# Latent scores split into a 64-row and a 32-row product, the projection's last tile reordered, and routing begun before the meeting

## What was changed

The latent keys are kept as two tiles: 64 rows a head, two heads one above the other in 128 partitions, and 32 rotary rows, shared by the heads, in four copies in 128 partitions. The queries are laid out to match. `scores_mla` computes a pair of heads at once, at steps 2 and 4, in place of `scores` of one head at steps 2, 3, 4 and 5. For the last tile of phase 1 `up_kv` goes ahead of chunk 1, and `turn_mla` between the two halves of chunk 2. DVE signals the meeting before phase 3 and goes on with the routing, and waits for the others only ahead of the slot columns. The first slot numbers are read before the second one-hot is made, and the first gate product is issued before the second gathered tile is turned. The gains of the latent norms come in two small loads of their own.

```diff
@@ TensorE, phase 1
-            def project(c, odd):
+            def project(c, odd, rows=range(KD)):
...
             def turn_mla():
                 pe.wait_ge(s.mla_normed, mln.next())
-                for c, bank, full, src in ((ta, PA, s.ta_full, qc), (tb, PB, s.tb_full, kc)):
+                for c, bank, full, src, parts in ((ta, PA, s.ta_full, qc, 4), (tb, PB, s.tb_full, kc, 3)):
                     pe.wait_ge(c.sem, c.next())
-                    for h in range(MH):
-                        t = pe.transpose(bank[0:MQ, h * P:(h + 1) * P], src[:, h, :], ident)
+                    for j in range(parts):
+                        t = pe.transpose(bank[:, j * P:(j + 1) * P], src[:, j * P:(j + 1) * P], ident)
                     t.then_inc(full, 1)
...
-                    project(1, odd)
-                    up_kv()
-                    if not last:
+                    if last:
+                        up_kv()
+                        project(1, odd)
+                        project(2, odd, range(KD // 2))
+                        turn_mla()
+                        project(2, odd, range(KD // 2, KD))
+                    else:
+                        project(1, odd)
+                        up_kv()
                         turn_x()
-                    project(2, odd)
-                    turn_mla()
+                        project(2, odd)
+                        turn_mla()
@@ TensorE, phase 2
+            def scores_mla(q, pair):
+
+                free_scores(2 * pair + 9, expd.k, biased.k)
+                at = HALF + pair * P
+                for half in range(2):
+                    ks = slice(half * HALF, (half + 1) * HALF)
+                    for h in range(2):
+                        r = slice(NOPE * h, NOPE * h + NOPE)
+                        pe.matmul(S[h][:, ks], q[r, at:at + P], knT[r, pair, ks], start=True, stop=False)
+                at += 2 * P
+                for h in range(2):
+                    for half in range(2):
+                        ks = slice(half * HALF, (half + 1) * HALF)
+                        r = slice((2 * h + half) * ROPE, (2 * h + half + 1) * ROPE)
+                        t = pe.matmul(S[h][:, ks], q[r, at:at + P], krT[r, ks], start=False, stop=True,
+                                      tile_position=((2 * h + half) * ROPE, 0))
+                    t.then_inc(s.scores_ready, 1)
...
-                        if u <= 5:
+                        if u < 2:
                             scores(q, u + 2)
+                        if u in (2, 4):
+                            scores_mla(q, u // 2 - 1)
@@ TensorE, phase 3
                 slot_ids(0, 2, 0)
-                turn_rows(1)
...
-                        gate_up(t, g, r, int(not (last and p == 5)))
+                        gate_up(t, g, r, int(not (first and p == 0 or last and p == 5)))
+                        if first and p == 0:
+                            turn_rows(1)
@@ loads
+        def load_small(sp, layer):
+            sp.dma_start(cur[:, :], small[layer]).then_inc(s.cur_loaded, 16)
+            with nc.allow_non_contiguous_dma(reason="two columns of 64 gains"):
+                for h in range(2):
+                    sp.dma_start(gqk[h * NOPE:(h + 1) * NOPE, :],
+                                 small[layer, 0:NOPE, C_MQG:C_MKG + 1]).then_inc(s.cur_loaded, 16)
@@ ACT, phase 1
                     keep_latents()
-                    keep_projected(i, ORDER[1:4])
-                    if not last:
+                    if last:
+                        keep_projected(i, ORDER[1:3])
+                        roots(12)
+                        keep_projected(i, ORDER[3:4])
+                        keep_mla(i - 1)
+                        roots(NSTAT)
+                        keep_projected(i, ORDER[4:])
+                    else:
...
@@ DVE, routing
                 do(dve.tensor_tensor(gates[:, 1, :], gates[:, 0, :], r8[:, 5, :], ALU.mult))
 
+                dve.wait_ge(s.phase_done, phase.next(5))
+                steady(dve)
                 c4 = cols.rearrange("p t (e c) -> p t e c", c=2)
...
             def phase3():
-                route()
                 dve.wait_ge(s.iota_loaded, iol.next())
                 onehot(0, 0, 0)
+                slot_ids(0, 0)
                 onehot(0, 1, 1)
-                slot_ids(0, 0)
                 slot_ids(1, 1)
...
                 phase2()
-                barrier(dve, phase)
+                steady(dve)
+                dve.drain().then_inc(s.phase_done, 1)
+                route()
                 phase3()
```

More of the change, by code:

```diff
@@ L399, in program @@
         kT = L.take(DH, SEQ)
-        kmT = L.take(MH, SEQ)
+        knT = L.take(MH // 2, SEQ)
+        krT = L.take(SEQ)
+        L.at += SEQ
         V = L.take(NT, DH * DV)
@@ L412, in program @@
         mj = L.take(MH * MQ + MH * P)
-        qc, kc = L.take(MH, MQ), L.take(MH, MQ)
+        qc, kc = L.take(MH * P), L.take(3 * P)
         latT = L.take(3, P)
-        rt, rt2 = L.take(MH, ROPE), L.take(MH, ROPE)
+        rt, rt2 = (flat(qreg, 7 * SEQ + i * MH * ROPE, (MH, ROPE)) for i in range(2))
         qout = L.take(2 * HALF)
         wuq, wukv = L.take(2, MH * MQ), L.take(MH * P)
+        qcn, kcn = (a[:, 0:MH * NOPE].rearrange("p (h d) -> p h d", h=MH) for a in (qc, kc))
+        qcr = qc[:, MH * NOPE:MH * P].rearrange("p (h a r) -> p h a r", h=MH, a=2)
+        kcr = kc[:, MH * NOPE:3 * P].rearrange("p (g r) -> p g r", g=4)
         rope = L.take(4 * NT, ROPE).rearrange("p (a t) r -> p a t r", a=4)
@@ L438, in program @@
         cf = sb("cf", [P, DH])
+        gqk = sb("gqk", [P, 2])
         slot = [wreg[:, 0:SLOT], wreg[:, SLOT:2 * SLOT], qreg[:, 0:SLOT], qreg[:, SLOT:2 * SLOT],
@@ L456, in program @@
         eids = L.take(2 * len(PASSES), 2).bitcast(U32)
+        mb = work[:, L.at:L.at + P].bitcast(BF16).rearrange("p (t e) -> p t e", t=NT)
+        L.at += P
         OH = work[:, L.at:L.at + NT * P].bitcast(BF16).rearrange("p (r t s) -> p r t s", r=2, t=NT)
@@ L460, in program @@
         L.at += NT * NE
-        mb = work[:, L.at:L.at + P].bitcast(BF16).rearrange("p (t e) -> p t e", t=NT)
-        L.at += P
         assert L.at <= WORK, L.at
@@ L706, in turn_x @@
                     t.then_inc(full, 1)
-            def project(c, odd):
+            def project(c, odd, rows=range(KD)):
                 c0, w = CHUNKS[c]
-                pe.wait_ge(s.proj_kept, kept.next())
-                for k in range(KD):
+                if rows[0] == 0:
+                    pe.wait_ge(s.proj_kept, kept.next())
+                for k in rows:
                     t = pe.matmul(PS[:, c * HALF:c * HALF + w], hT1[odd][:, k, :], win[:, k, c0:c0 + w],
                                   start=(k == 0), stop=(k == KD - 1))
-                t.then_inc(s.proj_full, 1)
+                if rows[-1] == KD - 1:
+                    t.then_inc(s.proj_full, 1)
             def project_first():
@@ L829, in scores @@
                         ks = slice(half * HALF, (half + 1) * HALF)
[L830 to L836, removed]
+                        r = slice(64 * (m % 2), 64 * (m % 2) + 64)
+                        t = pe.matmul(S[m % 2][:, ks], q[r, u * P:(u + 1) * P], kT[r, u, ks],
+                                      start=True, stop=True)
+                    t.then_inc(s.scores_ready, 1)
[14 more added lines that the diff above has]
+                                      tile_position=((2 * h + half) * ROPE, 0))
                     t.then_inc(s.scores_ready, 1)
@@ L1056, in phase3 @@
                 idr.next()
-            pe.wait_ge(s.consts_loaded, 22)
+            pe.wait_ge(s.consts_loaded, 21)
             with pe.Fori(0, DEPTH) as layer:
@@ L1124, in keep_mla @@
                 act.wait_ge(s.ta_full, ta.next())
-                scaled(qout[0:MQ, HALF:2 * HALF], PA[0:MQ, :], der[0:MQ, MQS:MQS + 1]).then_inc(s.ta_free, 1)
+                scaled(qout[:, HALF:HALF + 2 * P], PA[:, 0:2 * P], der[:, MQS:MQS + 1])
+                scaled(qout[:, HALF + 2 * P:2 * HALF], PA[:, 2 * P:4 * P], MQ ** -0.5).then_inc(s.ta_free, 1)
                 act.wait_ge(s.ta_free, mine.next() + 1)
@@ L1147, in body @@
                     keep_latents()
-                    keep_projected(i, ORDER[1:4])
-                    if not last:
+                    if last:
[6 more added lines that the diff above has]
+                    else:
+                        keep_projected(i, ORDER[1:4])
                         keep_x(1 - odd)
[L1151 to L1154, removed]
+                        roots(12)
+                        keep_projected(i, ORDER[4:])
+                        keep_mla(i - 1)
+                        roots(NSTAT)
                 with n.loop(act, "p1", 0, NT // 2 - 1) as j:
@@ L1263, in _ @@
             act.sem_inc(s.ya_ready, 1)
-            act.wait_ge(s.consts_loaded, 22)
+            act.wait_ge(s.consts_loaded, 21)
             with act.Fori(0, DEPTH) as layer:
@@ L1285, in _ @@
```

(28 more changed lines are left out.)

## What the kernel has to compute

```python
for l in range(DEPTH):                                   # DEPTH = 2
    proj = rms_norm(x, norm1_g[l]) @ w_in[l]              # 1024 x 2144
    dq, dk, dv, cq, ckv, kr, pu = split(proj)
    # differential attention: 4 heads, two score maps each, 64 wide, ALiBi bias, values 128 wide
    # latent attention: 4 heads
    q  = (rms_norm(cq)  @ w_uq).reshape(b, s, 4, 64 + 32)
    kv = (rms_norm(ckv) @ w_ukv).reshape(b, s, 4, 64 + 64)
    q_nope, q_rope = rms_norm(q[..., :64]), rotate(rms_norm(q[..., 64:]))
    k_nope, k_rope = rms_norm(kv[..., :64]), rotate(rms_norm(kr))   # k_rope: one for all heads
    sc = (einsum('bqhd,bkhd->bhqk', q_nope, k_nope)
          + einsum('bqhr,bkr->bhqk', q_rope, k_rope)) * 96 ** -0.5
    o_mla = softmax(sc) @ kv[..., 64:]
    x = x + concat([o_diff, o_mla, o_pool]) @ w_out[l]
    # experts: top group of 4, then top 2 of its 8 experts; SwiGLU, 1024 -> 256 -> 1024
    x = x + hier_moe(rms_norm(x, norm2_g[l]))
```

## Baseline

| what | value |
| --- | --- |
| time, median of 3 | 2203.16 us |
| profiled execution | 2202.58 us, span 2200.8 us |
| TensorE busy | 2001.4 us (91%) |
| DVE busy | 1102.1 us (50%) |
| ACT busy | 543.5 us (25%) |
| GpSimd busy | 226.2 us (10%) |
| granted TensorE clock, mean | 0.965 |
| HBM traffic | 175 GB/s over the span |

### Profiler output for the unedited kernel

One profiled execution on the slowest core, in us unless ns is written; L12 is line 12 of the kernel. 1 busy time (PEld: TensorE's weight loads), 2 busy tenths in 40 slices (PEclk: granted clock), 3 DMA queues, 4 the chain that ended last, 5 costly groups with the idle time before them and its releaser, 6 DMA issues.

```text
span 2200.8 us, 35090 instructions
## 1 busy us (share of the span) xinstructions
PE 2001.4 (91%) x12392; PEld 1063.3 (48%) x12392; DVE 1102.1 (50%) x2291; ACT 543.5 (25%) x1010; POOL 226.2 (10%) x311
## 2 busy tenths in 40 slices
PE   5999988999999779999699999799999996999992
PEld 3555545666666533333155555456666663333330
DVE  3545556666666442323135554666666664323224
ACT  0212123343444211111111111334444441111110
POOL 0000001111111111111000000011111111112110
PEclk9999999999999989999899999899999997999996
DMA  6011031311121479999721210332111116999986
GB/s 246 39 38 56 21 134 49 116 58 57 65 68 48 178 293 403 383 405 393 290 98 73 91 62 19 125 125 76 58 57 57 57 56 261 361 396 396 390 342 265
DMA packets 90488, 368.97 MB, mean 168 GB/s; under 512 B 14208, under 2 KB 15488, under 8 KB 71936
## 3 DMA queue, kind: packets, MB, share of 16 engines
q1 hardware_dynamic: 71936, 312.47, 37.2%
q0 software_dynamic: 13824, 33.58, 3.9%
q10 hardware_dynamic: 4608, 21.37, 2.4%
HBM read 321.23 MB, written 62.91 MB: 175 GB/s over the span
## 4 chain that ended last, share of the span: by engine, by line
PE 70%; issue 11%; DMA 8%; DVE 8%; ACT 1%; POOL 1%; SPq 0%; DVEq 0%; POOLq 0%; ACTq 0%
PE PS L712 17%; PE PS L1006 11%; PE PS L904 9%; DMA work<-h_dram,work 6%; PE PS L1022 6%; PE PS L832 5%; PE PS L854 3%; PE PS L722 3%; PE PS L835 3%; PE PS L867 2%; PE PB L845 2%; PE PA L845 1%; DVE work L1512 1%; DMA qreg<-y_dram 1%; PE PA L995 1%
## 5 line engine op out<-in xcount | busy, mean ns | idle before, releaser
L1006 PE MATMUL PS<-wreg,work 128*32 128x512 f32 x1920 | 284.5, 596 | 0.0
L1307 DVE COPY work<-PB 128x512 f32<-128x512 f32 (+1 forms) x232 | 157.2, 678 | 245.5 <-PE PB L769 103.1
L712 PE MATMUL PS<-wreg 128*128 128x512 f32 (+2 forms) x640 | 237.9, 525 | 1.8 <-ACT wreg L1098 1.8
L904 PE MATMUL PS<-wreg,work 128*128 128x512 f32 x512 | 227.5, 598 | 0.7
L1006 PE MATMUL PS<-qreg,work 128*32 128x512 f32 x1152 | 227.7, 597 | 0.0
L1512 DVE CUSTOM_DVE_ANT_0 work<-PS,wreg 128x1024 f32<-128x1024 f32 x128 | 152.5, 1220 | 94.5 <-PE PS L832 94.3
L1167 ACT ACTIVATE work<-work,mn 128x1024 f32<-128x1024 f32 x128 | 146.8, 1148 | 183.7 <-DVE mn L1512 181.8
L712 PE MATMUL PS<-wreg,work 128*128 128x512 f32 (+2 forms) x480 | 178.3, 524 | 0.0
L712 PEld LDWEIGHTS PS<-wreg 128*128 128x128 f32 x640 | 118.6, 190 | 102.7 <-issue 88.0
L1006 PEld LDWEIGHTS PS<-wreg,work 128*32 128x32 f32 x1920 | 75.4, 110 | 174.1 <-issue 169.4
L1735 DVE TENSOR_TENSOR work<-work,PS 128x256 f32<-128x256 f32 x48 | 20.2, 421 | 269.9 <-ACT work L1241 269.9
(11 more groups left out here) (213 smaller groups left out, 2777.9 us busy)
## 6 DMA issues: line engine op xcount, KB each, us to landing
wreg<-in_w_gate SPq DMA_DIRECT2D x40, 1024.0 KB, 7.8
wreg<-in_w_up SPq DMA_DIRECT2D x40, 1024.0 KB, 11.4
wreg<-in_w_down SPq DMA_DIRECT2D x40, 1024.0 KB, 12.8
qreg<-in_w_gate SPq DMA_DIRECT2D x24, 1024.0 KB, 6.5
qreg<-in_w_up SPq DMA_DIRECT2D x24, 1024.0 KB, 9.0
qreg<-in_w_down SPq DMA_DIRECT2D x24, 1024.0 KB, 13.3
out<-work SPq DMA_DIRECT2D x32, 512.0 KB, 2.7
wreg<-in_alibi SPq DMA_DIRECT2D x16, 1024.0 KB, 5.5
```

The source lines that it names most:

```text
L712: t = pe.matmul(PS[:, c * HALF:c * HALF + w], hT1[odd][:, k, :], win[:, k, c0:c0 + w], start=(k == 0), stop=(k == KD - 1))
L904: t = pe.matmul(OUT[half], catT[:, k, :], wo[:, k, half * HALF:(half + 1) * HALF], start=(k == 0), stop=(k == 5))
L1006: m = pe.matmul(GU[rows, :].rearrange("p (m n) -> p m n", m=2), gT[r][:, k, rows], gate_up_of(home(expert_in(t, b), g))[:, :, k, :], start ...
L1307: t = dve.tensor_copy(dst, src)
```

## Measured

The kernel now needs 1.9% more time.

The kernel with the change takes 2244.71 us (median of 4 runs, 2243.31 to 2249.48) against 2203.15 us before: ratio 1.0193, 95% interval 1.0175 to 1.0210, slower by 41.6 us. The forecast was 2206 us, with a range up to 2222.

A forecast was written before the change was run, and what follows sets the result against it. Limits: TensorE nearly even with the DVE/ACT softmax chain in attention tiles, DVE chains at the seams, DMA in mid expert loop. 2203 + 19 (tiles) - 10 (attention seam) - 7 (routing) + 1 (loads) = 2206 us, range 2188 to 2222.

The forecast's parts named there:

- the product itself would be cheaper: Attention tile, TensorE: a pair of latent heads, two times 1.88 us before, would take 2.8 us split, one less.
- the tile would nevertheless lose: Attention tile: second pair's first reduction near 521.5 instead of 520.30, moving later steps about 1.2 us; sixteen tiles, +19 us.
- a wait on both PSUM areas: Attention tile: the exponent before the second pair comes some 0.3 us later, because the first pair waits for both banks.
- the clock: Seam to attention: a clock that falls for a shorter time, one us of the 5 a layer; no term inside tiles.
- The seams: Projection to attention and routing to experts, DVE chains with TensorE idle: gains of 10 and 7 us.
- the seam to attention: Latent chain moves under the k chunk's projection: about 4 us plus one from the clock, 5 a layer, -10.
- the routing: Routing to experts: no meeting wait, about half the one-hots off the path, earlier gate product; 3.5 us a layer, -7.
- 1 us for the two small loads: Start of the kernel: two small loads ahead of the first x cost about 1 us.
- The strongest way to the other side: Softmax chain has unseen slack, attention tiles stay at their length, seams alone count: 2203 - 17 = 2186 us.
- the very slow case: Latent scores: if the 32-row products do not overlap, 32 pairs cost some 2.6 us more each, far slower.

## Review

### Why the prediction was wrong

The prediction was 2206 us; the kernel takes 2244.7.

**The main cause** is the split of the latent scores. Put alone on the kernel before, it brought the time from 2205.0 to 2248.2 us; the change without it took 2202.4. It costs in two ways.

1. *Latency in the softmax chain, about 28 us.* A pair of heads is computed in 2.99 us where one head took 1.72, and it hands over both heads only near its end. DVE reduces, ACT exponentiates and copies, and TensorE's next value product waits for that copy (2.08 us idle, before 0.5). The undisturbed tile went from 52.2 to 53.9 us; 1.73 us more in each of 16 tiles is 28 us, an estimate from the periods read, six in each layer. With the 32-row products left out, which ends each pair 1.07 us sooner, it was 52.2 us again; with them left out in the second pair alone it was 52.9. The sum of TensorE's work does not set the tile: without the 32-row products it computes latent scores for 3.84 us a tile, before the change for about 6.9 us, and both have tiles of 52.2 us.
2. *The granted clock, about 13 to 17 us.* In nine of the 16 tiles the clock fell to 0.50 in or right behind that idle time and the next value product took 2.8 to 3.6 instead of 2.0 us, 12.8 us more in sum; such a tile takes up to 55.6 us. With 14 needless turns (transposes of the identity) in the idle time all periods read were 53.9 us and the kernel took 2227.9 us instead of 2244.7; the traces show 13 us of that in attention, and leave the rest open.

28 and 17 less the 3 that the reorderings bring make 42, and 41.6 was measured. The sum closes better than its terms are known. The same two parts can be read from times alone: 25.5 us from the change without the split (2202.4) to the change with the needless turns (2227.9), and 16.8 us from there to the change (2244.7), the last with some 2 us of doubt, because the two were measured in different sessions.

**Step by step.** That the product itself would be cheaper was right, by half of what was said: 2.99 us against 3.44 for two heads (four products of 0.86), where one us less was forecast from durations that hold the tail of the pipeline. That the tile would nevertheless lose, because the second pair's first reduction comes late, was right, and the mechanism is shown. The term was mis-sized: 1.2 us a tile were forecast (19 in all), 1.73 were measured (28). In the two timelines 1.17 us of it lie between the start of the second pair's scores and its first reduction (1.92 us before, 3.09 after), where 0.9 was forecast; the other 0.57 us are there before those scores start, where 0.3 was forecast for a wait on both PSUM areas. The first pair's late end delays the turn of the last differential head behind it, that turn's copies, and so the next exponent.

The step that failed outright is the clock, put at nothing inside the tiles and worth 13 to 17 us. The forecast let the clock fall for a shorter time at the seam and left it out inside the tiles, although it counted on less TensorE work between the same waits. Before, the clock stood at 1.00 from 380 to 700 us; the forecast took that for granted, and did not ask whether it would outlast a longer idle time. The Trainium skill (TensorE: Matmul & The Clock Gate, Part 1) says that "the default state is throttled, and activity releases the throttle"; the kernel with the needless turns agrees, with a granted clock of 1.00 instead of 0.98 from 380 to 700 us and 16.8 us less.

The seams, from projection to attention and from routing to experts, were forecast at 17 us; the change without the split is 3.3 us faster than the kernel before (0.7 to 5.7). At the seam to attention the last maps are indeed turned 4.4 us sooner, measured from the start of the last projected tile. But the chain was moved onto the next wait: DVE stood 4.55 us for the bias table, whose load is issued only once the last projected chunk is kept, and that chunk is now kept 1.6 us later, measured from the same start; TensorE, idle again for 2.27 us, ran the second scores at a granted clock of 0.50. Of 5 us a layer about 2 were left: without the split the first output product of attention starts at 375.7 us against 377.6 in the first layer, and at 1454.2 against 1455.8 in the second. In the routing the first gate product starts 2.4 us sooner, counted from the start of the last router product (23.7 against 26.1 us), where 3.5 were forecast, and that is given back in the same pass: without the second turn ahead of it the product starts before the clock has risen. In the change without the split the gate product took 9.95 us against 7.20 before:

```profile
783.03 9.95 PE L1014 MATMUL PS<-wreg,work 128*32 128x512 f32 x64 [0.89 <-DVE work L1323]
...
794.25 1.28 ACT L1257 ACT_TABLE_LOAD   x1
795.55 0.38 ACT L1257 ACTIVATE work<-PS 128x256 f32<-128x256 f32 x1
796.44 0.44 PE L1037 MATMUL PS<-cst,work 128*128 128x128 f32 x2 [2.19 <-DVE work L1752]
```

```profile
783.00:787.00 4.00, 3.97 (x20) 1.13 (x24) 1.48 (x4) 0.00 (x0) 2.81 (x2) 0.50 0.90 320
```

The last row is a window: its stretch, the busy time of each engine, the granted clock, the DMA share and GB/s. The first 4 us of the product ran at 0.50, which is 1.2 GHz. The second turn, which before ran ahead of the product and itself at 0.50, now stands behind it with its two copies and a table load, where nothing covers them. The second gate product starts at 797.7 us, against 796.8 us before, although the last router product had started 2.0 us sooner: 38.5 us from there instead of 35.6, so the gain is given back and 2.9 us more. In the second layer it is 36.9 us instead of 35.3. So the traces show the new routing order as a loss, not as the 7 us of gain forecast. Moving Silu ahead of ACT's copy changed nothing (2203.1 against 2202.4 us), because DVE has the same copy ahead of its multiplication.

The forecast's 1 us for the two small loads is about what is seen: the first scores start at 315.4 us with the split and at 314.3 without. In all, 38.7 us were missed: by estimate 9 in the size of the latency, 13 to 17 in the clock, and 14 in the seams.

The strongest way to the other side, attention tiles that stay at their length (forecast at 2186 us, without the 1 us for the loads, and below the stated range), did not come about. Nor did the very slow case: the 32-row products do run four side by side, in 1.07 us.

### What to carry to other kernels

Where TensorE feeds a chain of other engines and waits for its end, cost a change of its products by the time from a free bank to the first result that the next engine can use, not by their sum: here TensorE saved 0.45 us a pair and the tile lost 1.73 us. Work that looks like cover may also hold the clock; look at the granted clock where you take it away, and price the next product at the low level. A wait that is removed uncovers the next one, so look up what lands or ends just behind it (here a 1 MB load, and the same copy on two engines) before counting the gain.

### What the runs showed that was not expected

- Row tiles of float32 score products overlap almost fully: four 64-row products of 512 columns, two side by side, take 1.92 us, and four 32-row ones, all side by side, 1.07 us, where one product of 96 rows takes 0.86 us by itself. The Trainium skill (TensorEngine Tiling (Array Packing), Performance Considerations) says that tiling makes TensorE faster but not the evacuation of PSUM; this trace agrees: the products of a pair shrink from 3.44 to 2.99 us, and DVE's reduction of a head stays at 1.22 and 1.23 us.
- An idle time of 2.08 us, the same in both kinds of tile, was followed by a fallen clock in some tiles (up to 3.6 us for the value product) and not in others (1.97 us). Of the 16 tiles nine were of the slow kind in the kernel with all products, and nine in the one without the 32-row ones. Why they come in one tile and not in the next is left open.
- A kernel got 16.8 us faster by 224 needless turns, 14 in each of 16 tiles.
